# Differential attention head pair by head pair: the projections of one pair before the scores of the next

## What was changed

The loop over heads becomes a loop over four pairs of heads. For each pair TensorE projects the pair's q unit, then its k unit, runs the four score maps, and projects the pair's v unit; the transposes and the products with v of the pair before stand between these. The weights are loaded in the new order (q, k, v of pair 0, then of pair 1, ...), the three scratch buffers are each given to q, k or v, and the high and low parts of a pair's units are made during the pair before. ScalarE and VectorE are put in an order that follows this one.

```diff
-            t = tiles_of("q", 4, "act") + tiles_of("k", 4, "act")
...
+            for p in range(DA_PAIRS):
+                t += [("q", p, "act")]
+                if p >= 1:
+                    t += [("aT", 2 * p - 2, "act")]
+                t += [("k", p, "act")]
+                if p >= 1:
+                    t += [("aT", 2 * p - 1, "act"), ("o", 2 * p - 2, "dve")]
+                t += [("s", 4 * p + i, "dve") for i in range(4)]
+                t += [("v", p, "act")]
+                if p >= 1:
+                    t += [("o", 2 * p - 1, "dve")]
...
# TensorE
-            project_channels(pe, "da", "q", 4, base, x, turned(2))
-            project_channels(pe, "da", "k", 4, base + 4, x)
-            for hd in range(H):
-                scores(hd)
-                if hd in DA_V_AT:
-                    project_tokens(pe, "da", "v", (DA_V_AT.index(hd),), base + 8, x)
-                if hd >= 1:
-                    turn(hd - 1)
-                if hd >= 2:
-                    pv(hd - 2)
+            for p in range(DA_PAIRS):
+                project_channels(pe, "da", "q", 1, base + 3 * p, x, turned(2) if p == 0 else None, at=p)
+                if p >= 1:
+                    turn(2 * p - 2)
+                project_channels(pe, "da", "k", 1, base + 3 * p + 1, x, at=p)
+                if p >= 1:
+                    turn(2 * p - 1)
+                    pv(2 * p - 2)
+                scores(2 * p)
+                scores(2 * p + 1)
+                project_tokens(pe, "da", "v", (p,), base + 2 * p + 2, x)
+                if p >= 1:
+                    pv(2 * p - 1)
+            turn(H - 2)
+            pv(H - 2)
             turn(H - 1)
-            pv(H - 2)
             pv(H - 1)
...
# ScalarE
+            def projected(name, p):
...
+                a.copy(dst[:, 512 * p:512 * (p + 1)], bank).then_inc(act_took, 1)
+                act.wait_ge(act_took, act_reads.next())
+                if p < DA_PAIRS - 1:
+                    unit_high(act, base + 3 * p + (3 if name == "q" else 4))
...
+            for p in range(DA_PAIRS):
+                projected("q", p)
+                if p >= 1:
+                    turned(2 * p - 2)
+                projected("k", p)
+                if p >= 1:
+                    turned(2 * p - 1)
+                exps(2 * p)
+                v_of(p)
+                exps(2 * p + 1)
+            turned(H - 2)
             turned(H - 1)
...
# VectorE
-            for i in range(3, 11):
-                unit_low(dve, plan["da_in"] + i)
...
+            for p in range(DA_PAIRS):
+                more = p < DA_PAIRS - 1
+                if more:
+                    unit_low(dve, base + 3 * p + 3)
+                if p >= 1:
+                    out_of(2 * p - 2)
+                for i in range(4):
+                    masked(4 * p + i)
+                if more:
+                    unit_low(dve, base + 3 * p + 4)
+                mix(2 * p)
+                if p >= 1:
+                    out_of(2 * p - 1)
+                if more:
+                    unit_low(dve, base + 3 * p + 5)
+                mix(2 * p + 1)
...
# order of the weight loads
-        plan["da_in"] = add_projection("da", "q", W["b_w_q"][0], 0, 4)
-        add_projection("da", "k", W["kv_w"], 0, 4)
-        add_projection("da", "v", W["kv_w"], D, 4)
+        for p in range(DA_PAIRS):
+            add_projection("da", "q", W["b_w_q"][0], 0, 1, p)
+            add_projection("da", "k", W["kv_w"], 0, 1, p)
+            add_projection("da", "v", W["kv_w"], D, 1, p)
         split_units(plan["da_in"], 12, (4, 8, 9))
```

More of the change, by code:

```diff
@@ L245, in build, with add_projection @@
         OUT_UNIT = "out_unit_done"
-        def add_projection(stage, name, w, c0, n):
+        def add_projection(stage, name, w, c0, n, at=0):
             base = len(units)
-            for i in range(n):
+            for i in range(at, at + n):
                 j = jobs.of[stage, name, i]
@@ L305, in passes, with project_channels @@
             return one(low_part, src[0], False, True)
-        def project_channels(pe, stage, name, n, base, src, low=None):
-            for i in range(n):
+        def project_channels(pe, stage, name, n, base, src, low=None, at=0):
+            base -= at
+            for i in range(at, at + n):
                 pe.wait_ge(*bank_free(stage, name, i))
@@ L320, in one @@
                     return mm
-                passes(pe, base + i, src, low if i == 0 else None, one).then_inc(psum_ready, 1)
+                passes(pe, base + i, src, low if i == at else None, one).then_inc(psum_ready, 1)
         def project_tokens(pe, stage, name, which, base, src):
@@ L1983, in wait_experts @@
             return lambda dve, t, c: dve.wait_ge(sem("experts_done"), TT * g.layer + t + 1)
-        DA_V_AT = (0, 1, 3, 5)
+        DA_PAIRS = H // 2
         def declare_da():
-            t = tiles_of("q", 4, "act") + tiles_of("k", 4, "act")
[L1990 to L1998, removed]
+            t = []
+            for p in range(DA_PAIRS):
[9 more added lines that the diff above has]
+                    t += [("o", 2 * p - 1, "dve")]
+            t += [("aT", H - 2, "act"), ("o", H - 2, "dve"), ("aT", H - 1, "act"), ("o", H - 1, "dve")]
             jobs.declare("da", t, EIGHT)
@@ L2067, in da_act @@
             act.wait_ge(sem("lam_lb_exp"), done("lam_lb_exp"))
[L2068 to L2074, removed]
+            def projected(name, p):
+                dst = {"q": da_q, "k": da_k}[name]
+                act.wait_ge(psum_ready, job("da", name, p))
+                bank = bank_of("da", name, p)
+                a.copy(dst[:, 512 * p:512 * (p + 1)], bank).then_inc(act_took, 1)
+                act.wait_ge(act_took, act_reads.next())
+                if p < DA_PAIRS - 1:
+                    unit_high(act, base + 3 * p + (3 if name == "q" else 4))
             def v_of(i):
@@ L2081, in v_of @@
                 act.wait_ge(act_took, act_reads.next())
-                if i == 0:
-                    unit_high(act, base + 11)
+                if i < DA_PAIRS - 1:
+                    unit_high(act, base + 3 * i + 5)
             def turned(hd):
@@ L2089, in turned, with exps @@
                 act.wait_ge(act_took, act_reads.next())
-            for hd in range(H):
+            def exps(hd):
                 for m in range(2):
@@ L2172, in out_of @@
                 dve.wait_ge(dve_took, dve_reads.next())
[L2174 to L2183, removed]
+            base = plan["da_in"]
+            for p in range(DA_PAIRS):
[14 more added lines that the diff above has]
+                mix(2 * p + 1)
             out_of(H - 2)
@@ L3202, in build @@
         declare_da()
-        plan["da_in"] = add_projection("da", "q", W["b_w_q"][0], 0, 4)
-        add_projection("da", "k", W["kv_w"], 0, 4)
-        add_projection("da", "v", W["kv_w"], D, 4)
+        plan["da_in"] = len(units)
+        for p in range(DA_PAIRS):
+            add_projection("da", "q", W["b_w_q"][0], 0, 1, p)
+            add_projection("da", "k", W["kv_w"], 0, 1, p)
+            add_projection("da", "v", W["kv_w"], D, 1, p)
         split_units(plan["da_in"], 12, (4, 8, 9))
```

## What the kernel has to compute

```python
keys, vals = shared_kv(h, kv_w)                   # x @ kv_w: 1024 -> 2048
q = x @ w_q                                       # 1024 -> 1024: 8 heads, 2 maps of 64
lam = exp(sum(lp[0]*lp[1])) - exp(sum(lp[2]*lp[3])) + lam_init
# for each block of 128 queries, s = 2 maps, h = 8 heads
s = einsum('sbhqd,sbhkd->sbhqk', q_blk, keys) * scale
p = softmax(where(mask, s, -inf), axis=-1)        # causal
a = p[0] - lam * p[1]
o = einsum('bhqk,bhkv->bhqv', a, vals)
o = rms_norm(o, subln_w) * (1.0 - lam_init)
out = o.reshape(b, t, 1024) @ w_out
```

## The kernel as it stood

| | |
|---|---|
| median of 3 runs | 3088.1 us (3085.34 to 3089.49) |
| time of the profiled execution | 3082.84 us |
| its span in the profile | 3081.2 us |
| TensorE busy | 2821.8 us, 92% of the span |
| VectorE busy | 1555.5 us, 50% |
| ScalarE busy | 907.1 us, 29% |
| granted TensorE clock, mean | 0.962 |
| chain that ended last | TensorE 60%, DMA 18% (MoE weights 17%), VectorE 17%, ScalarE 2% |

### Its profile

One profiled execution on the slowest core, in us unless ns is written; L12 is line 12 of the kernel. 1 busy time (PEld: TensorE's weight loads), 2 busy tenths in 40 slices (PEclk: granted clock), 3 DMA queues, 4 the chain that ended last, 5 costly groups with the idle time before them and its releaser, 6 DMA issues.

```text
span 3081.2 us, 41555 instructions
## 1 busy us (share of the span) xinstructions
PE 2821.8 (92%) x16728; PEld 2086.4 (68%) x16728; DVE 1555.5 (50%) x2133; ACT 907.1 (29%) x1016; POOL 215.0 (7%) x309
## 2 busy tenths in 40 slices
PE   8888999999868999999889999999978999989998
PEld 8787444444756444444588788878866878888887
DVE  7865111111565111111476756785589575567764
ACT  4522111101441110111333443454330244343442
POOL 2000000000000000000012000000066100002000
PEclk9998999999978999999999999999978999999999
DMA  9204899999514999999633554445530245542450
GB/s 314 95 1 164 350 422 422 422 422 406 199 55 190 420 422 422 422 422 403 219 108 105 166 188 156 141 139 190 178 96 1 92 155 190 164 137 83 158 184 26
DMA packets 274118, 681.86 MB, mean 221 GB/s; under 512 B 10984, under 2 KB 207856, under 8 KB 223296
## 3 DMA queue, kind: packets, MB, share of 16 engines
q1 hardware_dynamic: 266080, 639.79, 55.8%
q0 software_dynamic: 7904, 40.19, 3.6%
HBM read 678.88 MB, written 1.05 MB: 221 GB/s over the span
## 4 chain that ended last, share of the span: by engine, by line
PE 60%; DMA 18%; DVE 17%; ACT 2%; issue 2%; SPq 0%; POOL 0%; DVEq 0%; ACTq 0%; POOLq 0%
DMA ring<-moe_w 17%; PE psum L570 11%; PE psum L1683 8%; PE psum L586 7%; PE psum L333 6%; PE psum L317 6%; PE psum L571 5%; PE psum L347 5%; PE psum L1708 3%; PE psum L2248 2%; PE psum L1666 1%; DVE ring_r L286 1%; DVE scratch L3153 1%; DVE scratch L846 1%; DVE h L499 1%
## 5 line engine op out<-in xcount | busy, mean ns | idle before, releaser
L570 PE MATMUL psum<-scratch_r,scratch_r 128*128 128x512 f32 x1408 | 499.1, 399 | 2.1 <-DVE scratch_r L430 2.1
L1683 PE MATMUL psum<-ring,scratch 128*64 128x512 f32 x2016 | 450.2, 595 | 43.3 <-DMA ring<-moe_w 43.3
L571 PE MATMUL psum<-scratch_r,ring_r 128*128 128x256 f32 x1408 | 395.3, 281 | 0.0
L1683 PEld LDWEIGHTS psum<-ring,scratch 128*64 128x64 f32 x2016 | 146.6, 137 | 321.0 <-issue 317.2
L570 PEld LDWEIGHTS psum<-scratch_r,scratch_r 128*128 128x128 f32 x1408 | 264.6, 188 | 70.7 <-DVE scratch_r L430 5.4
L626 DVE TENSOR_TENSOR ring_r<-ring,scratch_r 128x2048 fp32r<-128x2048 f32 x132 | 294.7, 2284 | 18.8 <-ACT scratch_r L619 18.6
L1882 DVE SCALAR_TENSOR_TENSOR hT_r<-psum,small,hT_r 128x512 fp32r<-128x512 f32 x66 | 46.5, 746 | 453.5 <-ACT hT_r L1821 453.5
L286 DVE TENSOR_TENSOR ring_r<-ring,scratch_r 128x2048 fp32r<-128x2048 f32 x88 | 203.2, 2321 | 128.0 <-ACT scratch_r L281 126.9
L571 PEld LDWEIGHTS psum<-scratch_r,ring_r 128*128 128x128 f32 x1408 | 265.9, 189 | 1.4
L619 ACT CAST scratch_r<-ring 128x2048 fp32r<-128x2048 f32 x132 | 247.2, 1913 | 60.2 <-PE psum L586 60.0
L586 PE MATMUL psum<-scratch_r 128*128 128x512 f32 x704 | 218.9, 392 | 2.4 <-DVE scratch_r L668 2.4
(11 more groups left out here) (522 smaller groups left out, 4196.9 us busy)
## 6 DMA issues: line engine op xcount, KB each, us to landing
ring<-moe_w SPq DMA_DIRECT2D x372, 1024.0 KB, 20.6
ring<-ffn_w_gate_up SPq DMA_DIRECT2D x88, 1024.0 KB, 5.1
ring<-ffn_w_down SPq DMA_DIRECT2D x44, 1024.0 KB, 4.8
ring<-hgrn_w_in SPq DMA_DIRECT2D x32, 1024.0 KB, 5.6
scratch<-moe_w POOLq DMA_DIRECT2D x24, 1024.0 KB, 11.3
ring<-a_w_in SPq DMA_DIRECT2D x16, 1024.0 KB, 13.0
ring<-mlstm_w_in SPq DMA_DIRECT2D x12, 1024.0 KB, 5.2
ring<-kv_w SPq DMA_DIRECT2D x8, 1024.0 KB, 11.9
```

The costliest lines, as they stand in the source:

```text
L570: pe.matmul(bank, w[0][:, j, fc], both[:, :, j, :], start=(j == 0), stop=False)
L571: mm = pe.matmul(bank[:, 0:T], w[1][:, j, fc], both[:, 0, j, :], start=False, stop=(j == KT - 1))
L1683: mm = pe.matmul(psum[c, k, :], xg[:, j, c], ws[x][:, i, k, :], start=(j == 0), stop=(j == KT - 1))
```

## Timing with the edit

Faster: a run takes 1.1% less time than it did.

| | before | after |
|---|---|---|
| median, first set of runs | 3087.74 us (6 runs, 3085.07 to 3089.49) | 3053.65 us (6 runs, 3047.83 to 3058.76) |
| time of the profiled execution | 3082.84 us | 3058.76 us |
| its span in the profile | 3081.2 us | 3057.2 us |
| TensorE busy in the whole span | 2821.8 us | 2822.6 us |
| attention stage: first q matmul to last copy of an output | 124.3 us | 93.5 us |

The ratio of the times is 0.9892, with a 95% interval of 0.9878 to 0.9906: 34.1 us less. The profiled execution after is the slowest of its six, and the one before is faster than all six of its own, so their difference of 24 us is smaller than that of the medians. The stage itself is read from the traces, where it is 30.8 us shorter.

A forecast was written before the change was run, and what follows sets the result against it. The prediction took TensorE to bound the attention stage: 48.5 us q and k, about 25 v, 13.4 head matmuls, 2 copies (89), plus a 9 us tail, 98 us. That is 26.5 us less, giving 3061.5 us, range 3054 to 3071.

The forecast's parts named there:

- That TensorE would set the pace, with VectorE ready in time: Attention stage, each pair: VectorE needs about 16.4 us against 22 us of TensorE, so TensorE sets the pace.
- a tail of about 9 us: Behind the last v unit: a copy, the last head's exponentials, mix, transposes, product and copy, about 9 us.
- q and k would cost 48.5 us as before: Attention stage: TensorE needs 48.5 us for the q and k projections.
- the stage's gain would reach the end whole: Behind the attention stage: norm, output projection and MoE wait for its end, so the whole gain shows, 3061.5 us.
- The sum of 98 us for the stage: Attention stage: 89 us of TensorE work and copy waits plus a 9 us tail, 98 us, 26.5 us less.
- The v units: Attention stage: four v units take TensorE about 25 us, from 6.6 us seen for one before the change.
- the matmuls of the heads ahead of the tail: Attention stage: 1.9 us of TensorE matmuls for each head, some 13.4 us before the tail.
- scores waited once for a copy: Attention stage: the forecast counted about 2 us for copies that scores wait for.
- the lower end of the range: Whole kernel: the forecast time of 3061.5 us had a range from 3054 to 3071 us.
- The danger that the in-order queues would hold each other up: Attention stage: low parts standing behind masks and mixes in program-order queues could cause waits; slower overall had chance 0.04.
- the forecast's worst case: Attention stage: three pairs each wait 13 us for masks, exponentials and mixes, giving about 3100 us.

## Looking back

### Why the prediction was right, and by how much it fell short

The main cause of the measured outcome: TensorE no longer waits for the softmax of a pair, because the next pair's q and k projections run in that time. (The attention stage runs from the first q matmul to the last copy of an output.) In the traces the waits of TensorE in the attention stage fell from 26.6 to 4.4 us, and the same matmuls, which before ran at a lowered granted clock behind the longer waits, took 89.1 us instead of 97.7. Together that is the 30.8 us by which the stage became shorter (124.3 to 93.5 us), of a gain of 34.1 us in the medians (ratio 0.9892, interval 0.9878 to 0.9906). When every pair was made to finish its softmax before the next pair's projections, with loads and order otherwise as changed, 36.4 us came back, and the kernel was as slow as before (ratio 1.0005). About 7 of these were VectorE's split of the next weights, which then stood ahead of the last steps of the softmax: that kernel was 1.8 us slower than the one before, and with the split moved behind the softmax it was 5.3 us faster. So without the overlap 5.3 of some 34 us are left.

Point by point:

- *That TensorE would set the pace, with VectorE ready in time*: right. Between 812 and 857 us, in the middle of the new stage, TensorE was busy without a gap, and VectorE for 18.95 of 23 and 17.92 of 22 us (16.4 of 22 forecast).
- *That the last v unit would be followed by a tail of about 9 us*: right, 8.9 us.
- *That q and k would cost 48.5 us as before*: right, 48.3 us (13.78 us for the first two units, six at 5.76 us).
- *That the stage's gain would reach the end whole*: nothing of it was lost to the wait for expert weights. Counted from the stage's start, the next layer begins 33.6 us sooner, 30.8 us from the stage and 2.8 us from what lies behind it. The two profiled executions differ by only 24 us at their ends, but the layers behind are the same code in both, and they took anything from 1573.5 to 1580.9 us in the profiled executions of the eight kernels.
- *The sum of 98 us for the stage, 26.5 us less* (98 from 124.3 is 26.3): the step that was off in size. The stage took 93.5 us. The v units took 23.8 us, not 25; the matmuls of the heads ahead of the tail 11.8, not 13.4; and scores waited once for a copy, 0.7 us, not 2. The two larger terms went wrong in different ways. The v units were priced from the loop before, where one took 6.60 us, its first matmuls at a lowered clock; in the new order the granted clock was 1.00 there, and one takes 5.93 us (four of 6.60 us would be 26.4, so the 25 already stood a little lower). The matmuls of a head were priced at 1.9 us, from a place where the granted clock was 1.00 already, so there the clock was not the cause. Seven heads were counted, but only six transposes and five products with v stand ahead of the tail, which is the whole 1.6 us; the scores of all eight heads took 6.5 us, as much as seven had been priced at. Of the 7.6 us by which the gain of the medians exceeds the forecast 26.5, 4.3 us lie in the stage (30.8 against 26.5); the other 3.3 us lie outside it and were not forecast. Together they put the measured median, 3053.65 us, 0.35 us under the lower end of the range.
- *The danger that the in-order queues would hold each other up*: the forecast's worst case, three pairs waiting 13 us each, did not come about; ahead of the last v unit the longest wait was 0.7 us. But the danger is real. With the overlap undone and two low parts of 2.29 us left ahead of the steps that mix the two softmax maps, the stretch from a pair's v unit to the next pair's q unit took 11.4 us, and 8.2 us with those parts moved behind.

Three other explanations were tried. That the pairing itself brings the gain: with q and k all projected first and the loop by pairs kept, the kernel was 6.7 us faster than before, a fifth. That the clock brings it: with idle matmuls in TensorE's waits the granted clock of the old loop rose to 1.00 and its stage was 9.0 us shorter, which agrees with the 8.6 us read from the busy times, and the kernel 6.4 us faster. That the order of loads and the parts made a pair ahead bring it: with these kept and the overlap undone, the kernel was 1.8 us slower than before, and 5.3 us faster with the parts out of the way.

The Trainium skill, on the page "TensorE: Matmul & The Clock Gate", section "HAM oscillation — how this bites in real kernels", tells of a kernel whose matmuls start at the lower clock again behind every wait for DMA. The trace agrees and widens it: here the engine waited for VectorE, four times for 5.35 us, the granted clock behind these waits was 0.50 of full speed (1.2 of 2.4 GHz), and three transposes took 0.90 us there instead of 0.33. The Trainium skill, on the same page, section "Loop structure matters more than you think", says that the loop nest decides whether matmuls stay at full clock. The windows over the stage agree: 0.83 before, 0.96 after, with the same matmuls.

What stays open: about 3 us of the 34.1 lie outside the stage. In the profiled executions 2.8 us are won between its end and the first wait for expert weights, 2.0 of them in the output projection. Here it is before, after, and in another execution of the changed kernel (start us, us, engine, tile, line, matmuls):

```profile
930.22 25.32 PE psum L347 x192
```

```profile
901.02 23.31 PE psum L348 x192
```

```profile
899.57 24.81 PE psum L348 x192
```

The changed kernel itself took either time, and in the first layer, which the change does not touch, the same projection took 25.48 us in the execution before and 23.31 us in the one after. So these 2 us cannot be put down to the change.

### What to carry to other kernels

Where one engine waits for a chain on others at every step of a loop, look for work of its own that is done in one block ahead of that loop and depends on nothing in it, and deal it out as cover; then compare, step by step, the chain's length with the cover's. Price the new order at the clock it will run at, not at the clock of the waiting loop (6.60 against 5.93 us for a v unit here), and by the steps that will really stand ahead of its tail. Count the waits twice: for themselves and for the slower start behind them. In queues that run in program order, what is prepared for the next step must stand behind what this step still waits for, or be covered itself.

### What the runs showed of the hardware that was not expected

An f32 matmul of 128x512 used as a filler leaves two records and costs 0.87 us at full clock (eleven took 9.5 us), about twice the time counted on from one record. And the same output projection, 192 matmuls of the same kernel, took 23.31 us in one execution and 24.81 us in another; over its first 5 us the granted clock was 1.00 in the one and 0.66 in the other. A difference of 2 us between two traces in such a stage proves nothing by itself.
